# Eight key gathers issued three, three and two behind the latents of three units

### What does this kernel compute?

```python
def mla_attend(q_lat, q_pe, q_pos, ckv, kpe, k_pos):
    s = (jnp.einsum("bqhc,bkc->bhqk", q_lat, ckv, preferred_element_type=jnp.float32)
         + jnp.einsum("bqhr,bkr->bhqk", q_pe, kpe, preferred_element_type=jnp.float32)) * MLA_SCALE
    s = jnp.where(k_pos[None, None, None, :] <= q_pos[None, None, :, None], s, -jnp.inf)
    p = jax.nn.softmax(s, axis=-1).astype(ckv.dtype)
    return jnp.einsum("bhqk,bkc->bqhc", p, ckv)
...
        ckv_past = cache_ckv[l, page_table].reshape(DB, past, KV_LORA)
        kpe_past = cache_kpe[l, page_table].reshape(DB, past, QK_ROPE)
```

### What does the change do?

The eight gathers of a sequence's keys are no longer all issued behind the latents of its first unit. Three are issued behind the latents of the first unit, three behind those of the second and two behind those of the third. Their number, their destinations and what waits for them stay as they are.

```diff
-                    if j == 0:
-
-                        for half in range(2):
-                            for pg in range(GP):
-                                g = b * NG + half * 4 + pg
-                                pool.indirect_dma_start(
-                                    KPT[:, b % 2, half, pg, :], None,
-                                    cache_kpe.rearrange("l n r t -> (l n r) t"),
-                                    bass.IndirectOffsetOnAxis(ap=IDXK[:, l, g:g + 1], axis=0))\
-                                    .then_inc(S[f"kp_landed{b % 2}"], 16)
+                    for n in range(3 * j, min(3 * j + 3, 2 * GP)):
+                        half, pg = n // GP, n % GP
+                        g = b * NG + half * 4 + pg
+                        pool.indirect_dma_start(
+                            KPT[:, b % 2, half, pg, :], None,
+                            cache_kpe.rearrange("l n r t -> (l n r) t"),
+                            bass.IndirectOffsetOnAxis(ap=IDXK[:, l, g:g + 1], axis=0))\
+                            .then_inc(S[f"kp_landed{b % 2}"], 16)
```

### What did one profiled run look like?

The page is one execution under the profiler, slowest core; times in us unless marked ns, Lnnn a source line. Parts: engine busy times, 40 slices in busy tenths (PEclk is TensorE's granted clock), DMA queues, the critical chain, the costliest instruction groups (busy, mean ns, idle before and its releaser), DMA issues.

```text
span 2714.2 us, 42434 instructions
## 1 busy us (share of the span) xinstructions
PE 2426.4 (89%) x16724; PEld 2111.5 (78%) x16724; DVE 1253.4 (46%) x2051; ACT 846.2 (31%) x1507; POOL 241.3 (9%) x260
## 2 busy tenths in 40 slices
PE   6856999899998999999886689999999989999995
PEld 5844555679997998998785555557899979899984
DVE  3363334343334664564445434334433356636634
ACT  1211333343222432232222123333332143313323
POOL 0002554000000000000000045520000000000000
PEclk9975999899999999999997779999999989999997
DMA  3202555002222222222121145520122312222220
GB/s 131 72 27 75 171 163 169 1 9 78 86 82 62 62 79 86 70 80 88 53 71 42 35 143 165 170 91 1 41 83 85 83 39 78 91 66 78 90 68 35
DMA packets 65047, 216.79 MB, mean 80 GB/s; under 512 B 10462, under 2 KB 14354, under 8 KB 64802
## 3 DMA queue, kind: packets, MB, share of 16 engines
q1 hardware_dynamic: 34192, 132.19, 15.4%
q0 software_dynamic: 22528, 75.51, 8.7%
q10 hardware_dynamic: 8242, 7.93, 1.2%
HBM read 210.70 MB, written 4.90 MB: 79 GB/s over the span
## 4 chain that ended last, share of the span: by engine, by line
PE 87%; DVE 6%; ACT 3%; issue 1%; ACTq 1%; DMA 1%; DVEq 1%; POOL 0%; POOLq 0%
PE PS L741 56%; PE PS L927 5%; PE PS L961 4%; PE PS L944 2%; PE PS L951 2%; PE PS L947 2%; PE PS L772 2%; PE PS L1060 1%; PE PS L761 1%; PE PS L934 1%; PE PS L1038 1%; ACT m_X L438 1%; ACT m_XH L399 1%; PE PS L1049 1%; DVE m_RS L1250 1%
## 5 line engine op out<-in xcount | busy, mean ns | idle before, releaser
L741 PE MATMUL PS<-m_XH,m_WH 128*128 128x288 f32 x2560 | 726.7, 298 | 47.6 <-DVE m_XL L1145 44.7
L741 PE MATMUL PS<-m_XL,m_WH 128*128 128x288 f32 x2560 | 723.0, 297 | 0.0
L741 PE MATMUL PS<-m_XH,m_WL 128*128 128x288 f32 x2560 | 550.1, 296 | 0.0
L741 PEld LDWEIGHTS PS<-m_XH,m_WH 128*128 128x128 f32 x2560 | 486.7, 190 | 53.1 <-issue 44.1
L741 PEld LDWEIGHTS PS<-m_XL,m_WH 128*128 128x128 f32 x2560 | 487.7, 190 | 0.0
L741 PEld LDWEIGHTS PS<-m_XH,m_WL 128*128 128x128 f32 x2560 | 414.6, 189 | 0.0
L399 ACT ACTIVATE m_WH<-m_WS 128x1024 fp32r<-128x1024 f32 (+2 forms) x228 | 251.7, 1104 | 477.2 <-PE PS L741 463.3
L1145 DVE TENSOR_TENSOR m_WL<-m_WS,m_WH 128x1024 fp32r<-128x1024 f32 (+2 forms) x228 | 292.2, 1282 | 175.3 <-ACT m_WH L399 164.4
L376 POOL DMA_INDIRECT m_RAW<-in_cache_ckv,m_IDXS x128 | 120.2, 939 | 1515.7 <-DVEq L299 1111.1
L741 PE MATMUL PS<-m_HH,m_WH 128*128 128x288 f32 x704 | 198.2, 296 | 0.0
L741 PE MATMUL PS<-m_HL,m_WH 128*128 128x288 f32 x704 | 196.9, 295 | 0.0
(11 more groups left out here) (308 smaller groups left out, 3554.3 us busy)
## 6 DMA issues: line engine op xcount, KB each, us to landing
m_WS<-in_w_units SPq DMA_DIRECT2D x192, 512.0 KB
m_WS<-in_w_units SPq DMA_DIRECT2D x32, 704.0 KB
m_WS<-in_w_units SPq DMA_DIRECT2D x4, 576.0 KB
m_XIO<-in_x_prompt SPq DMA_DIRECT2D x1, 2048.0 KB, 12.8
m_RAW<-in_cache_ckv,m_IDXS POOLq DMA_INDIRECT x128, 5.0
m_KPT<-in_cache_kpe,m_IDXK POOLq DMA_INDIRECT x128
out<-m_XIO SPq DMA_DIRECT2D x1, 2048.0 KB, 6.8
m_CST<-in_consts SPq DMA_DIRECT2D x1, 1330.5 KB, 7.3
```

Source lines behind the costliest of these rows:

```text
L741: mm = pe.matmul(PS[0:rows, 2 * par + h, (1 - h) * at0:(1 - h) * at0 + HT], w(part, k), x(k)[:, h * HT:(h + 1) * HT], start=(k == 0 and pa ...
```

### How long did it take before?

| what | value |
|---|---|
| median time of three runs | 2710.83 us (2709.38 to 2712.45) |
| the profiled execution: its time, its span | 2715.98 us, 2714.2 us |
| TensorE matmul, busy | 2426.4 us (89%) |
| VectorE, ScalarE, GpSimd, busy | 1253.4, 846.2, 241.3 us |
| chain that ended last: TensorE, GpSimd | 87%, 0% |
| gathers of latents (L376): number, mean, start to landing | 128, 939 ns, median 5.0 us |
| gathers of rotary keys (L386): number, mean | 128, 945 ns |
| first start of L376 in each layer | 249.31 and 1579.66 us |
| rotary part of the scores (L951), two units in succession | starts at 278.45 and 285.54 us |

### Faster or slower?

New time over old: 1.0066, so slower.

The kernel now takes 2727.99 us (median of nine runs, 2723.78 to 2738.12) beside 2710.05 us (ten runs, 2706.8 to 2712.6) of the kernel before: a ratio of 1.0066, 95% interval 1.0054 to 1.0078, which is 15 to 21 us slower. The profiled execution has a span of 2721.3 us beside 2714.2 us. TensorE's busy time over the whole span hardly moved (2426.1 us beside 2426.4), but that hides two differences of opposite sign. In the stage of the two layers, from the first gather of a layer to the start of its last values matmuls, TensorE was busy for 481.7 us instead of 475.9; outside of it, in this pair of executions, for 6.1 us less.

The account below looks back on a forecast made before the run. The prediction took TensorE to bound the attention stage at 7.08 us a unit, with the cost at each layer's start: 7.6 us of later scores plus 3 us for the clock gave 2721 us, 8 times in 10 between 2716 and 2727.

Parts of the forecast that it names:

- The direction and the cause: Start of each layer's stage: slower, 0.82 for over 0.2%, because the last key gather moves from 10th to 14th.
- The wait: First unit's scores in each layer: keys land later, delaying them 5.0 us in the second layer, 2.6 in the first.
- It cannot be hidden: Second layer's start: the next unit's transposes wait for a VectorE copy after these scores, 3.59 us idle, so delay stays.
- The clock: Matmuls behind the longer wait: TensorE's granted clock may fall, some 1 to 2 us a layer; 3 us added in all.
- the sum: Whole kernel: score delays of both layers, 7.6 us, plus 3 us for the clock, giving 2721 us.
- Later sequences: Last two keys, behind the third unit's latents: about 11 us available; four gathers (5 us) and 3 to 5 us landing fit.

### Why was the prediction right or wrong?

The direction and the cause were right; 2721 us was too low, and the 2727.99 us measured lie just above the range, which ended at 2727 us. The "stage" below is the time from the first gather of a layer to the start of its last values matmuls, in one profiled execution; the "rotary part" is the last part of a unit's scores, which needs the rotary keys.

The main cause is the place of the last key gather at the start of the stage. The first unit's scores need all eight, and in each layer the last moved from the 10th to the 14th gather, with nothing yet gathered ahead. With the first sequence's eight gathers together again, and all others spread, the kernel took 2711.97 us beside 2710.85 us of before (ratio 0.9999, interval 0.9982 to 1.0015); with only the first sequence spread it took 2726.98 us (ratio 1.0067). With the first sequence's eight together behind the second unit's latents, the last of them as the 12th gather, it took 2715.49 us. In the second layer the rotary part starts 14.18, 16.21 and 19.04 us behind the first gather for the 10th, 12th and 14th place. So the whole loss that the runs can show is in the first sequence of each layer.

**The wait: right, in the first layer partly by luck.** The prediction moved the scores of the first unit 5.0 us later in the second layer and 2.6 us in the first, 7.6 us in all. Counted from the first gather of the layer, they start 4.86 and 2.90 us later, 7.76 us in all. The last gather was said to land 2.9 us after its issue; from its issue to the scores it is 2.80 us in the second layer and 3.26 us in the first. The 2.6 us of the first layer rested on how the profiled execution of before ran: TensorE did the latent part of the first scores at half the clock (1.97 us instead of 1.08) and came late to the keys. The profiled executions with the first sequence together and with only the first sequence spread both had the full clock there, and their scores start 14.19 and 19.67 us behind the first gather, 5.48 us apart.

**It cannot be hidden: right.** The next unit's transposes wait for a VectorE copy behind these scores, and still come 3.6 us after TensorE's last matmul. The delay is carried to the end of the stage, which is 6.03 us longer in the first layer and 7.37 us in the second.

**The clock: the step that failed, in its size.** The prediction put "some 1 to 2 us a layer" on a lower clock behind the longer wait, without a row to size it, and added 3 us in all. The trace shows 5.3 us: the rotary part takes 1.88 and 1.97 us in the two layers instead of 1.07, the values of the new tokens 3.78 us in both instead of 1.99, that is 2.60 and 2.69 us more. The trace of before had what was needed to size it: the two groups, which are all that TensorE does between this wait and its next idle time, take 1.07 and 1.99 us at full clock, so half the clock could cost about 3 us a layer (an estimate from these durations). The granted clock behind the wait in the second layer is 0.50 of full, its level of 1.2 GHz. The Trainium skill, "TensorE: Matmul & The Clock Gate", section "What's actually happening", says that the throttled state is the default and that activity releases it. The rows of the second layer agree with this: the clock is 1.00 ahead of the wait, 0.86 as the mean within it and 0.50 behind.

With extra matmuls in the wait, whose result nothing reads, the kernel took 2723.39 us. In the first layer the scores started hardly sooner (19.29 us behind the first gather instead of 19.62), but both groups were back at 1.07 and 1.99 us, and that layer's stage was 3.11 us shorter than with the change. In the second layer 2.41 us of idle time were left, and only 0.74 us of the stage came back. That ties the term to the idle time itself; the trace shows it, while the times alone do not (ratio to before 1.0036 to 1.0078, beside 1.0054 to 1.0078 for the change). With 5.3 us in place of 3 the sum gives about 2724 us, inside the range: the term explains 2.3 of the 7 us by which 2721 us was too low.

**Later sequences: right.** The last two keys of a later sequence, issued behind the third unit's latents, were expected to fit into about 11 us. In the first layer the last of the second sequence's is issued 6.65 us before its use, and the longest landing of a key gather in the profile took 4.5 us. TensorE waits for keys twice in the whole execution, 7.4 us in all, both times at the first sequence of a layer.

**What is left over.** Waits and clock make 7.76 + 5.29 = 13.05 us, and the stage is 13.40 us longer over the two layers; the second unit of the first layer, at half the clock for longer (6.38 us from its transposes to its rotary part instead of 5.83), makes most of the rest. The medians differ by 17.9 us, with an interval of 15 to 21 us. The 1 to 8 us between are not explained in full. A part can be how the profiled execution of before ran in its first layer, as said above. Between two executions that both had the full clock there, with the first sequence together and with only the first sequence spread, the two stages are 14.63 us apart, and this is all of the difference between their times (2713.31 and 2726.75 us). How often an execution has the full clock there is not on record. Outside the two stages the change has 2218.6 us (2721.3 less both stages) and the kernel before 2224.9 us, the lowest and the highest of the six profiled executions, so the 7.1 us between their two spans understate the loss. What makes the medians differ by more than the stages stays open.

### What carries over to other kernels?

A reorder of transfers that is harmless where buffers run several units ahead is still paid at the start of a stage, when the buffers are empty and the first consumer waits for the last of its transfers: count, for every layer, which gather in the queue the first use needs. Smoothing the load on an engine that waits for buffers (GpSimd here) buys nothing while TensorE is never short of data. And when a wait on TensorE grows by a few microseconds, price also the matmuls behind it at half the clock: here 5.3 us came on top of scores that started 7.8 us later.

### What did the hardware show that was not expected?

The clock can fall after a wait has ended, in the middle of the work behind it. In the second layer, with the first sequence's eight gathers together behind the second unit's latents, TensorE was idle for 1.35 us; the rotary part behind it ran at full clock, 1.07 us, and the values that follow fell to 3.32 us. Without that wait, with the eight behind the first unit's latents, those values took 1.99 us. After 2.41 us, with extra matmuls ahead of the wait, it was the same, 1.07 and 3.48 us. With the change both groups were at half almost from their start: 1.88 and 3.78 us after 2.90 us of idle time in the first layer, 1.97 and 3.78 us after 4.48 us in the second. A short wait can thus be paid for by matmuls that come a microsecond after its end.

Latents in front of a gather of keys hold it up only a little. Where TensorE waited for the last gather of keys, the scores started 2.49 us after its issue when it stood behind seven other gathers of keys (one such wait). They started 2.80 to 3.29 us after it in the four waits of the change and of the kernel with only the first sequence spread, where two gathers of latents and one of keys stood right in front: 0.3 to 0.8 us more.
